# Twelve modulation words and four attention steps of a dense stage, put in another order

## The edit

1. `A1` leaves the front of the string, and the other A words are spread. Each `Q` is split into `Qt` (transposes, and ScalarE's copy) and `Qv` (product with the values), and an A word stands between the two.
2. `SigH` moves behind `Qv0`, `SigN` behind `Qt3 A10`; `A2` moves behind `Ncmp`.
3. An A word between the two F words of a unit (A4, A6), or between `Bh0` and `Bh1` (A10), cannot give its place back before the unit ahead of it. The new table `FREES` gives both back at the later word.
4. SP loads six units, not five, ahead of the compression weights `Wc`; the load of `lvl` (448 KB) moves from ScalarE's first DMA issues to just behind its wait for `F0`.
5. `branches_until` and `fills_until` put the two waits that were fixed at `F21` on the count that the new order gives.

```diff
-        ORDER = "A0 A1 F0 F1 Hpre F2 F3 H0 F4 H1 F5 H2 F6 H3 F7 H4 F8 H5 F9 H6 Nrope F10 H7 F11 H8 Nqk F12 Ho Nkv F13 A2 Gate Hgate " \
-                "Ncmp Ht F14 Nkc F15 Nsc A3 F16 Npc M0 F17 SigH Q0 A4 M1 F18 Q1 M2 F19 A5 Q2 A6 M3 F20 F21 Bh0 SigN Q3 Bh1 A7 Nout A8 A9 A10 A11 Bn"
+        ORDER = "A0 F0 F1 Hpre F2 F3 H0 F4 H1 F5 H2 F6 H3 F7 H4 F8 H5 F9 H6 Nrope F10 H7 F11 H8 A1 Nqk F12 Ho Nkv F13 Gate Hgate " \
+                "Ncmp A2 Ht F14 Nkc F15 Nsc A3 F16 Npc A4 M0 F17 Qt0 A5 Qv0 SigH M1 F18 Qt1 A6 Qv1 M2 F19 A7 A8 Qt2 A9 Qv2 M3 F20 F21 " \
+                "Bh0 Qt3 A10 SigN Qv3 Bh1 A11 Nout Bn"
...
+            if w == "Bh0" or w[0] == "F" and int(w[1:]) % 2 == 0:
+                held = [w]
+            elif w[0] == "A" and held:
+                held.append(w)
+            else:
+                FREES[w] = max(len(held), 1)
+                held = []
...
-                for k in range(5):
+                for k in range(RING):
                     load_unit(sp, k)
...
-                a.dma_start(lvl[:], A["cst"][:, CO["lvl"][0]:CO["tie32"][0]]).then_inc(s_lvl, 16)
...
+                    if n == 0:
+                        a.dma_start(lvl[:], A["cst"][:, CO["lvl"][0]:CO["tie32"][0]]).then_inc(s_lvl, 16)
...
-                    if m > kept("F21"):
-                        pe.wait_ge(b_hm, 2)
+                    if branches_until(f"A{j}"):
+                        pe.wait_ge(b_hm, branches_until(f"A{j}"))
...
+                def Qv(n):
+                    i, ty = STEPS[n]
                     pe.wait_ge(s_ptk, [1, 2, 4, 6][n])
...
-                        pe.sem_inc(units_used, 1)
+                        pe.sem_inc(units_used, FREES["Bh1"])
```

More of the change, by code:

```diff
@@ L159, in bass_block_pair, with branches_until, fills_until @@
                 units += cols(A["w_in"], c0, c1)
+        FREES, held = {}, []
+        for w in ORDER.split():
+            if w not in FILL + ["Bh0", "Bh1"]:
+                continue
+            if w == "Bh0" or w[0] == "F" and int(w[1:]) % 2 == 0:
[5 more added lines that the diff above has]
+                held = []
+        WORDS = ORDER.split()
+        def branches_until(w):
+            return sum(b in WORDS[:WORDS.index(w)] for b in ("Bh0", "Bh1"))
+        def fills_until(w):
+            return sum(f in FILL for f in WORDS[:WORDS.index(w)])
         def kept(w):
@@ L406, in _ @@
                 sp.dma_start(Wc[64:128], A["w_cmp_v"][0].rearrange("(l d) e -> d l e", l=32)).then_inc(s_wc, 16)
-                for k in range(5, K_MOE1 + 4):
+                for k in range(RING, K_MOE1 + 4):
                     load_unit(sp, k)
@@ L625, in Ada @@
                     na.activation(modrow[:, j, :], ps[:, 6 + m % 2, 0:128], ACT.Copy).then_inc(s_pev, 1)
-                    a.sem_inc(units_used, 1)
+                    if f"A{j}" in FREES:
+                        a.sem_inc(units_used, FREES[f"A{j}"])
                 def F(n):
@@ L641, in F @@
                     if h:
-                        a.sem_inc(units_used, 1)
+                        a.sem_inc(units_used, FREES[f"F{n}"])
                 def Hpre():
@@ L719, in M, with Qt @@
                     ins.then_inc(s_exp, 1)
-                def Q(n):
+                def Qt(n):
                     i, ty = STEPS[n]
@@ L749, in _ @@
                 follow(dict(F=F, A=Ada, Hpre=Hpre, H=H, Ho=Ho, Gate=Gate, SigH=SigH, SigN=SigN, Nqk=Nqk, Nkv=Nkv, Nkc=Nkc, Nsc=Nsc,
-                            Npc=Npc, Ht=Ht, M=M, Q=Q, Nout=Nout, Bn=Bn))
+                            Npc=Npc, Ht=Ht, M=M, Qt=Qt, Qv=Qv, Nout=Nout, Bn=Bn))
             @block.tensor
@@ L930, in Bh @@
                     unit_arrived(pe, K_BR_HG)
-                    pe.wait_ge(s_pev, kept("F21"))
+                    pe.wait_ge(s_pev, fills_until(f"Bh{i}"))
                     if i:
@@ L986, in Bn @@
                     pe.sem_inc(units_used, 2)
-                follow(dict(F=F, A=Ada, H=H, Ho=Ho, Ht=Ht, Nqk=Nqk, Nkv=Nkv, Ncmp=Ncmp, Nkc=Nkc, Nsc=Nsc, Npc=Npc, M=M, Q=Q,
+                follow(dict(F=F, A=Ada, H=H, Ho=Ho, Ht=Ht, Nqk=Nqk, Nkv=Nkv, Ncmp=Ncmp, Nkc=Nkc, Nsc=Nsc, Npc=Npc, M=M, Qt=Qt, Qv=Qv,
                             Bh=Bh, Nout=Nout, Bn=Bn))
```

## What the kernel has to compute

```python
h = rmsnorm(x, attn_norm)
proj = h @ w_in                       # 1024 x 5400, eleven column sections
o_nsa = nsa_mixer(q, k/v, gates, ...) # compressed + selected + window attention
o_hg = hgrn2_mixer(hg_q, hg_f, hg_i, lb)
mixed = gate_nsa * (o_nsa @ w_br_nsa) + gate_hg * (o_hg @ w_br_hg)
x = x + mixed @ w_out
x = x + hier_moe(rmsnorm(x, ffn_norm), ...)   # 32 experts
...
mod = silu(c) @ w_ada + b_ada         # 1024 x 6144, second block; needs c alone
```

## Baseline

| | |
|---|---|
| median of 3 runs | 2057.06 us (2049.76 to 2058.68) |
| profiled execution, its own time | 2057.86 us |
| its span | 2056.1 us |
| TensorE matmul busy | 1641.3 us (80%) |
| VectorE, ScalarE, GpSimd busy | 488.9, 247.9, 109.7 us |
| HBM traffic | 687.18 MB, mean 334 GB/s |
| mean granted TensorE clock | 0.905 |

### Profiler output for the unedited kernel

One profiled execution on the slowest core, in us unless ns is written; L12 is line 12 of the kernel. 1 busy time (PEld: TensorE's weight loads), 2 busy tenths in 40 slices (PEclk: granted clock), 3 DMA queues, 4 the chain that ended last, 5 costly groups with the idle time before them and its releaser, 6 DMA issues. The chain is left out here.

```text
span 2056.1 us, 21455 instructions
## 1 busy us (share of the span) xinstructions
PE 1641.3 (80%) x8738; PEld 763.5 (37%) x8738; DVE 488.9 (24%) x733; ACT 247.9 (12%) x426; POOL 109.7 (5%) x262
## 2 busy tenths in 40 slices
PE   6999887666666666569848898988898988889986
PEld 5655553422222212256424333333333333333332
DVE  2632302211100101259561111111101111111013
ACT  2123210100000000113210000000000000000001
POOL 0030000593000000000000000000000000000000
PEclk9999988788878888779868999999999999999998
DMA  9544363599999999742334999999999999999994
GB/s 335 206 153 165 134 254 141 221 420 421 421 421 421 421 421 421 281 143 82 123 143 180 427 428 427 427 428 427 427 427 428 428 427 428 428 427 425 428 428 174
DMA packets 100868, 687.18 MB, mean 334 GB/s; under 512 B 17927, under 2 KB 19128, under 8 KB 51416
## 3 DMA queue, kind: packets, MB, share of 16 engines
q1 hardware_dynamic: 96066, 679.12, 80.4%
q10 hardware_dynamic: 4758, 7.45, 1.1%
HBM read 685.49 MB, written 1.05 MB: 334 GB/s over the span
## 5 line engine op out<-in xcount | busy, mean ns | idle before, releaser
L1260 PE MATMUL ps<-ring,hT 128*64 128x512 f32 x2048 | 454.3, 601 | 33.9 <-DMA ring<-in_w_dram 33.9
L1287 PE MATMUL ps<-ring,m_hidT 128*64 128x512 f32 (+1 forms) x1536 | 305.4, 644 | 57.8 <-DMA ring<-in_w_down_dram 33.0
L1260 PEld LDWEIGHTS ps<-ring,hT 128*64 128x64 f32 x2048 | 154.9, 138 | 331.3 <-issue 331.3
L1256 PE MATMUL ps<-ring,hT 128*32 128x512 f32 x1024 | 163.9, 800 | 110.3 <-DMA ring<-in_w_up_dram 64.1
L1287 PEld LDWEIGHTS ps<-ring,m_hidT 128*64 128x64 f32 (+1 forms) x1536 | 93.3, 137 | 254.2 <-issue 231.6
L1358 DVE TENSOR_SCALAR Wp<-ps 128x1024 f32<-128x1024 f32 x16 | 19.6, 1225 | 462.7 <-PE ps L1260 462.7
L1256 PEld LDWEIGHTS ps<-ring,hT 128*32 128x32 f32 x1024 | 42.9, 141 | 229.4 <-issue 180.7
L792 PE MATMUL ps<-ring,hT 128*128 128x512 f32 (+1 forms) x288 | 122.0, 577 | 0.0
L1213 PEld LDWEIGHTS ps<-m_Pm,hn 128*128 128x128 f32 x832 | 98.3, 197 | 27.9 <-issue 20.1
L1213 PE MATMUL ps<-m_Pm,hn 128*128 128x128 f32 x832 | 103.3, 284 | 6.1 <-DVE m_Pm L1205 6.1
L1370 DVE COPY hT<-ps 128x512 f32<-128x512 f32 x24 | 16.6, 692 | 378.7 <-PE ps L1287 378.7
(11 more groups left out here) (402 smaller groups left out, 1371.7 us busy)
## 6 DMA issues: line engine op xcount, KB each, us to landing
ring<-in_w_dram SPq DMA_DIRECT2D x192, 2048.0 KB, 16.0
ring<-in_w_gate_dram SPq DMA_DIRECT2D x32, 2048.0 KB, 19.6
ring<-in_w_up_dram SPq DMA_DIRECT2D x32, 2048.0 KB, 21.0
ring<-in_w_down_dram SPq DMA_DIRECT2D x32, 2048.0 KB, 20.3
ring<-in_w_in_dram SPq DMA_DIRECT2D x14, 2048.0 KB, 13.9
ring<-in_w_ada_dram SPq DMA_DIRECT2D x12, 2048.0 KB, 10.3
ring<-in_w_out_dram SPq DMA_DIRECT2D x4, 2048.0 KB, 9.9
ring<-in_w_br_hg_dram SPq DMA_DIRECT2D x1, 2048.0 KB, 7.8
```

What stands on the lines that cost most here:

```text
L1256: ins = nt.matmul(ps[r, u // 2, :], xgT[:, 4 * HALVES[u] + t, r], w[:, c:c + 512], start=u % 2 == 0 and t == 0, stop=u % 2 == 1 and t == 3 ...
L1260: ins = nt.matmul(ps[64 * e:64 * e + 64, b, :], xgT[:, 2 * u + t, 64 * e:64 * e + 64], w[:, c:c + 512], start=False, stop=u == 3 and t == ...
L1287: ins = nt.matmul(ps[r, C0 + h, :], hidT[:, n * u + t, r], w[:, c:c + 512], start=u == 0 and t == 0, stop=n * u + t == FT - 1, tile_positi ...
```

## Measured

| | before | after |
|---|---|---|
| median | 2055.19 us (2049.76 to 2058.68, 4 runs) | 2018.94 us (2017.28 to 2020.14, 4 runs) |
| profiled execution, its own time and its span | 2057.86, 2056.1 | 2017.28, 2015.5 |
| TensorE matmul busy | 1641.3 (80%) | 1625.2 (81%) |
| start of w_out | 321.44 | 283.15 |
| first gather of the first expert layer | 382.86 | 344.27 |

A forecast was written before the change was run, and what follows sets the result against it. Stage one was taken as bound by TensorE's words in order, plus its waits and the lowered clock, with the weight stream bounding the expert layers. Eleven terms summed to -36.3 from the profiled 2057.86, giving 2021.6 us, range 2012 to 2038.

The forecast's parts named there:

- 1 front: Start of stage one: A0 starts earlier, transposes follow at once, F0 starts at 21.7 to 21.9; -5.7 us.
- 3 A1 before Nqk: A1 fills the 2.02 us wait for GpSimd, and the stretch behind stays at full clock; -1.7 us.
- 6 Q0: First attention step: without SigH ahead of the copy, and with A5 covering it, 12.67 becomes 6.1; -6.6 us.
- 8 Q2: Third attention step, F19 to F20: A7, A8 and A9 cover its waits, 18.86 becomes 14.2; -4.6 us.
- 9 Q3: Fourth attention step, Bh0 to the end of Bh1: A10 beneath the copy, 24.91 becomes 22.2; -2.7 us.
- 10 tail: Between Bh1 and Bn: 16.32 becomes 5.7, including a new 1.2 us wait for ScalarE's copies; -10.7 us.
- the five stretches' 14.9 us: Around the attention steps and tail: what the lowered clock took, 3.4 + 1.7 + 3.4 + 3.5 + 2.9.
- The clock rival: Attention steps: the clock falls all the same, since values may not hold it; 14.9 us back, 2036.5 us, 15%.
- The rule of the Trainium skill: Front: transposes do not count as work for the clock; an estimate of 3 us more, 2024.6 us.
- that rival: Stage one's start: the front gives nothing and lvl comes late; 5.7 + 4.6 us back, 2031.9 us, 8%.
- the slower rival: A4 to A11: units come late with places returned in pairs; 46.1 us slower if all are caught, 2104 us, 5%.
- Nothing arrives at the end: Expert layers: their stream sets the end by itself and stage one only waits earlier; 2057 us, 6%.

The follow-up runs named there:

- e1: Changed kernel with the A words of the four attention steps moved from between Qt and Qv to just behind Qv; 2038.06 us, ratio 0.9903.
- e3: Changed kernel with its front as before: A1 second, five units ahead of Wc, lvl at ScalarE's start; 2023.95 us, ratio 0.9847.
- e4: Changed kernel with A4 to A6 inside the first three steps and A7 to A11 at the end as before; 2036.42 us, ratio 0.9899.
- e5: Changed kernel with the 16 value matmuls of the third step issued three times over; 2024.75 us in one run.
- e6: Changed kernel with A11 moved into Bn, between the w_br_nsa product and the transposes, with its own bank; 2016.5 us, ratio 0.9795.
- e8: Changed kernel with A9 and A10 put behind A7 and A8, four A words in a row before Qt2; 2029.65 us in one run.
- e10: Changed kernel with A3 to A6 in a row behind Npc, where the weight stream rests; 2025.62 us in one run.
- e2: Kernel before with one edit, SigH moved behind Q0; 2049.38 us, ratio 0.997.
- e9: Changed kernel with A0 out of the front, as in e7, and 32 more transposes ahead of the norm's 16; 2022.62 us in one run.
- e7: Changed kernel with A0 moved from the front to between F18 and Qt1; 2021.34 us, ratio 0.9822.

## Looking back

### Why the prediction was right

The forecast was 2021.6 us and the median is 2018.94. Term by term, by the stretches of the two profiled executions:

| term | predicted | measured |
|---|---|---|
| 1 front | -5.7 | 27.63 to 21.92: -5.7 |
| 2 lvl and Wc | 0 | 0 |
| 3 A1 before Nqk | -1.7 | 10.52 to 8.83: -1.7 |
| 4 A2 behind Ncmp | -1.6 | 1.76 to 0.17: -1.6 |
| 5 A4 before M0 | +0.8 | +0.65 |
| 6 Q0 | -6.6 | 12.67 to 5.71: -7.0 |
| 7 Q1 | -0.8 | 9.27 to 8.35: -0.9 |
| 8 Q2 | -4.6 | 18.86 to 13.76: -5.1 |
| 9 Q3 | -2.7 | 24.91 to 21.58: -3.3 |
| 10 tail | -10.7 | 16.32 to 5.72: -10.6 |
| 11 Bn's first product | -2.7 | 16.86 to 13.97: -2.9 |
| sum | -36.3 | -38.2; w_out -38.3 |

**What was sized too dear.** Terms 6, 8 and 9 add up words at the prices of the earlier trace rows: large values at 4.0 took 3.79, and two words without a wait between them overlap by some 0.1 us at each seam. That is 1.5 of the 1.9 us by which the measured sum is larger. So the w_br_nsa product came 35.4 us earlier where 33 to 34 were named. In the medians nothing of the 1.9 is left: they differ by 36.25, the sum itself. The 2.7 us between forecast and median come from subtracting the sum from a profiled execution that lies 2.7 above the median before. That the medians meet the sum to 0.1 is luck, given their scatter.

**The clock** was a large part of the argument (the five stretches' 14.9 us and the 1.7 of term 3) and held: with the waits filled it stayed full, and e1, the same words beside the waits, lost 11.9 us to it. The clock rival's premise was half right: values did not bring the clock back while they ran, but they hold it. Its price never fell due, because no fall began. What the prediction took too firmly is that a fall belongs to a certain wait: with A1 back at the front in e3 the rope's wait was there again and the clock stayed. So the exact 1.7 of term 3 is the luck of the profiled pair, and the last transposes, whose loss of 1.7 the prediction kept, may lose nothing.

**The front** came to the tenth, and that is partly luck. The 16 transposes took 2.99 us against 2.9, with the clock on record as full at 20.33. But A0 began at 14.62, 0.9 earlier than before and not the 1.4 that were sized from lvl's bytes, and the last copy of hT made TensorE wait 0.52 and not 0.8. In the six runs that have the same front (e1, e4, e5, e6, e8, e10) A0 began at 15.39 to 15.59, and with lvl in front at 15.48, 15.94 and 16.15 (the kernel before, e2, e3): some 0.5 by the middle values. F0 began at 21.39 to 22.75 in the six, as the clock rose earlier or later. The rule of the Trainium skill named at e9 would have given some 3 us more.

**lvl** was issued at 29.13 and landed 6.1 us later at 35.2, ahead of the 36.8 at which VectorE wanted it; that rival falls.

**The tail** was right in sum, and its new wait of 1.2 measured 1.22. Its cause was only half told: "five A words and the waits among them" contained 3.6 us of stops in the middle of words (below), which went away with the words' new places. The prediction had not seen them, and its sum is right because it replaced the whole stretch.

**The units in pairs.** No A word after A0 waited for a DMA, so the slower rival has nothing to show. **Nothing arrives at the end** falls with the slices above.

### What to carry to other kernels

Work that is free to stand anywhere belongs inside the waits between two dependent steps of the same engine; split the step to get at the wait. Beside the waits instead of in them, the same words cost 16 to 19 us more; of the 19 in the trace only 6 are the waits and 12 the clock behind them: so value a wait on TensorE by the stretch at half clock that follows, as the windows show it, and expect that stretch to come in some executions and not in others. And an engine's table load ahead of a copy that TensorE waits for is worth moving by itself (6 us for one word moved by one place).

### What the runs showed of the hardware

**TensorE stopped in the middle of a word while the weight stream ran.** In the kernel before, A8 to A11 have two idle times inside a run of matmuls on data that had landed some 20 us earlier, released by nothing that the profile shows. The timeline of TensorE and the stretch, kernel before:

```profile
291.85 3.69 PE L767 MATMUL ps<-ring,cwide 128*32 128x128 f32 x127 [1.29 <-issue]
297.88 0.42 PE L767 MATMUL ps<-ring,cwide 128*32 128x128 f32 x1 [2.33 <-issue]
```

```profile
288.00:298.00 10.00, 6.38 (x224) 5.84 (x212) 0.00 (x0) 0.88 (x4) 0.00 (x0) 0.99 1.02 407
```

The same queue of instruction transfers (16 KB each) has one that starts at 289.4 and one at 295.4, each 2.4 to 2.5 us before TensorE resumes, while the DMA share is 1.02. In e4 the pairs are 270.8 and 273.23, 276.9 and 279.52; in e8 214.5 and 217.00. e2, which has the order of the kernel before at this place, has the stops too (1.07 and 2.87, at a share of 1.02). With a DMA share of 0.02 (e10) such transfers went by unnoticed. The reading is that TensorE's code arrived late behind weights; it rests on these times alone. The transfers were not slow once begun: the two of the kernel before took 1.0 us each, those of e10 1.2 and 1.3. Whether they were asked for late or waited for their turn stays open.

**The clock's falls behind short waits do not repeat.** Behind the rope's wait it fell after 2.02 us in the kernel before and did not after 1.75 with the front undone; behind 1.11 it fell at Q1 of e1 and not at Q0; behind 2.46 the last transposes took 3.43 us in the change and 1.86 in e7. Which wait costs the clock can only be read from the execution at hand.
